# Other batch places left out in block 1's round, ScalarE takes the attention outputs out of PSUM, and the one-hot products of the expert decode are in bfloat16

**Profile.** One profiled execution on the slowest core, in us unless ns is written; L12 is line 12 of the kernel. 1 busy time (PEld: TensorE's weight loads), 2 busy tenths in 40 slices (PEclk: granted clock), 3 DMA queues, 4 the chain that ended last, 5 costly groups with the idle time before them and its releaser, 6 DMA issues.

```text
span 1788.2 us, 15589 instructions
## 1 busy us (share of the span) xinstructions
PE 1355.9 (76%) x4828; PEld 795.7 (44%) x4828; DVE 1319.7 (74%) x3007; ACT 389.0 (22%) x897; POOL 591.9 (33%) x518
## 2 busy tenths in 40 slices
PE   8998857988998776498788675888677776655554
PEld 7865653865664652144376232344464321111111
DVE  2514279778777388968767897889668979888887
ACT  0133121113432121355111222544101220000000
POOL 0000023324333133343343443435324446544440
PEclk9999988989999888698899987899889888777777
DMA  7544349989899977899999999999999999999995
GB/s 275 235 141 163 117 187 423 421 348 394 346 373 406 386 308 294 360 406 378 419 418 419 420 418 420 393 398 402 416 417 421 422 421 422 421 422 422 421 421 235
DMA packets 98979, 649.65 MB, mean 363 GB/s; under 512 B 10448, under 2 KB 11984, under 8 KB 23248
## 3 DMA queue, kind: packets, MB, share of 16 engines
q0 software_dynamic: 73728, 536.90, 73.3%
q1 hardware_dynamic: 25168, 111.76, 15.9%
HBM read 646.52 MB, written 2.10 MB: 363 GB/s over the span
## 4 chain that ended last, share of the span: by engine, by line
PE 39%; DVE 29%; DMA 24%; issue 4%; ACT 3%; POOL 1%; DVEq 0%; SPq 0%; POOLq 0%; ACTq 0%
DMA ring<-in_uv,idx 13%; PE psum L1409 11%; DVE ring L951 11%; PE psum L1219 9%; DMA proj<-in_w_chunks 6%; PE psum L1370 5%; PE psum L1204 4%; DVE y_dve L973 3%; DMA proj<-in_uv,idx 3%; DMA wbuf<-in_w_chunks 2%; PE psum L1275 2%; DVE proj L951 2%; PE psum L1337 2%; PE psum L1349 1%; PE psum L1304 1%
## 5 line engine op out<-in xcount | busy, mean ns | idle before, releaser
L640 POOL DMA_INDIRECT ring<-in_uv,idx x439 | 504.4, 1149 | 1051.8 <-PE psum L1409 676.7
L1409 PE MATMUL psum<-ring,proj 128*128 128x512 f32 x1108 | 595.6, 685 | 245.2 <-DVE proj L968 132.4
L951 DVE CUSTOM_DVE_ANT_0 ring<-ring,h 128x1024 f32<-128x1024 f32 x439 | 521.8, 1222 | 70.1 <-DMA ring<-in_uv,idx 66.3
L1409 PEld LDWEIGHTS psum<-ring,proj 128*128 128x128 f32 x1108 | 227.1, 215 | 575.8 <-issue 239.1
L1136 ACT ACTIVATE gelu<-dots 128x2 f32<-128x2 f32 x256 | 51.4, 203 | 824.2 <-DVE dots L951 823.8
L973 DVE SCALAR_TENSOR_TENSOR y_dve<-ring,wts,y_dve 128x1024 f32<-128x1024 f32 x162 | 207.4, 1280 | 2.0
L1409 PE MATMUL psum<-proj 128*128 128x512 f32 x172 | 102.4, 727 | 58.7 <-DVE proj L968 48.2
L1219 PE MATMUL psum<-wbuf,proj 128*128 128x256 f32 x576 | 131.3, 383 | 0.0
L640 POOL DMA_INDIRECT proj<-in_uv,idx x73 | 87.1, 1193 | 108.4 <-PE psum L1409 88.1
L1219 PEld LDWEIGHTS psum<-wbuf,proj 128*128 128x128 f32 x576 | 108.9, 192 | 20.7 <-issue 5.6
L773 DVE TENSOR_REDUCE negmax<-psum 128x1 f32<-128x512 f32 x64 | 42.7, 688 | 90.3 <-PE psum L1275 89.9
(11 more groups left out here) (175 smaller groups left out, 1398.7 us busy)
## 6 DMA issues: line engine op xcount, KB each, us to landing
wbuf<-in_w_chunks SPq DMA_DIRECT2D x28, 1024.0 KB, 20.1
proj<-in_w_chunks SPq DMA_DIRECT2D x26, 1024.0 KB, 18.6
ring<-in_w_in SPq DMA_DIRECT2D x17, 1024.0 KB, 9.9
wbuf<-in_w_in SPq DMA_DIRECT2D x12, 1024.0 KB, 9.1
ring<-in_w_chunks SPq DMA_DIRECT2D x10, 1024.0 KB, 5.0
ring<-in_uv,idx POOLq DMA_INDIRECT x439, 14.5
work<-in_w_chunks SPq DMA_DIRECT2D x16, 256.0 KB, 16.1
ring<-in_xT SPq DMA_DIRECT2D x4, 512.0 KB, 6.8
```

Of the source, the lines that this page charges most:

```text
L640: nc.gpsimd.indirect_dma_start(out=slot(n), out_offset=None, in_=uv_d, in_offset=bass.IndirectOffsetOnAxis(ap=idx[c % 2][:, i:i + 1], axis ...
L951: ins = v.tensor_tensor_reduce(out=u, in0=u, in1=h[B // BATCHES % 2][:], scale=1.0, scalar=0.0, op0=ALU.mult, op1=ALU.add, accum_out=dots[ ...
L1409: ins = t_.matmul(bank[j][:], diag_of(n), slot(n)[:, D + j * 512:D + (j + 1) * 512], start=False, stop=False, skip_group_check=True)
```

**Timings so far.**

- median of 3 runs: 1787.2 us
- the profiled execution, its own time: 1790.02 us
- its span in the profile: 1788.2 us
- VectorE busy: 1319.7 us (74%)
- TensorE matmul busy: 1355.9 us (76%)
- ScalarE busy: 389.0 us (22%)
- gathers (software queue): 536.90 MB, 73.3% of 16 engines' span
- weights and the rest (hardware queue): 111.76 MB, 15.9%
- HBM traffic, mean: 363 GB/s

**Reference program.**

```python
proj = x @ w_in                                     # 1024 -> 4352 columns
ya = gqa_attention(rope(rms(qa)), rope(rms(ka)), va)        # 8 heads of 64
yb = rms_norm(diff_attention(rope(qb), rope(kb), vb)) * 0.8 # 4 heads of 128
merged = sigmoid(gA) * (ya @ w_proj_a) + sigmoid(gB) * (yb @ w_proj_b)
h = layer_norm(ALPHA * x + merged @ w_out)
# PEER
q = (h @ w_query).reshape(T, 8, 2, 128)
s = einsum('thid,hind->thin', q, sub_keys)          # 16 rows of 128 key scores
sv, si = top_k(s, 16)
cand = sv[:, :, 0, :, None] + sv[:, :, 1, None, :]
cv, ci = top_k(cand, 16)
experts = i1[ci // 16] * 128 + i2[ci % 16]          # i1, i2 are rows of si
u, v = u_table[experts], v_table[experts]           # 128 rows of each, per token
y = sum(gelu(h . u) * softmax(cv) * v)
out = layer_norm(ALPHA * h + y)
```

**Change tried.** Three edits. `USED` marks other places as used in block 1's round: two of the twenty now lie right behind `query0` and `keys0` (a G3 and a G2 place), and three instead of five lie behind `keys3`, among the selection. In the attention, the division by the softmax sum together with the copy out of PSUM, and for the differential heads the plain copy, are ScalarE activations and no longer VectorE instructions; VectorE keeps the reciprocal. The one-hot tiles `eq` and the index table `sif` of the decode are bfloat16; the comparison that writes `eq` still reads float32, and the sum over it still writes float32.

```diff
-DVE_STEPS = 210
+DVE_STEPS = 202
-USED = "-xxxxxxxxxxx--x-x--xx-x-x-x-x-x-"
+USED = "-xxxxxxxxxxx--x-xxxxx--x--x--x--"
-        eq = [W(n).rearrange("p (k a) -> p k a", a=TOPK) for n in range(2)]
+        eq = [work[:, n * 1024:n * 1024 + 512].bitcast(BF16).rearrange("p (k a) -> p k a", a=TOPK) for n in range(2)]
...
+        rsum_inverted = sem("rsum_inverted")
...                                                  # VectorE, attend
                 if 0 <= u < AH:
                     dve.wait_ge(probs_ready, b * NSM + u + 1)
-                    steps.alone(v.reciprocal(rs_inv[:, u:u + 1], rsum[:, u:u + 1]))
-                    dve.wait_ge(o_ready, b * UNITS + u + 1)
-                    v.tensor_scalar(yab[:, u * HD:(u + 1) * HD], o_bank(b, u)[:, 0:HD],
-                                    rs_inv[:, u:u + 1], None, ALU.mult).then_inc(o_taken, 1)
-                elif AH <= u < UNITS:
-                    dve.wait_ge(o_ready, b * UNITS + u + 1)
-                    c0 = AH * HD + (u - AH) * 2 * HD
-                    v.tensor_copy(yab[:, c0:c0 + 2 * HD], o_bank(b, u)[:, 0:2 * HD]).then_inc(o_taken, 1)
+                    v.reciprocal(rs_inv[:, u:u + 1], rsum[:, u:u + 1]).then_inc(rsum_inverted, 1)
...                                                  # decode, choose
-                sif = small(n, 6, SLOTS).rearrange("p (h i k) -> p h i k", h=4, i=2)
+                sif = small(n, 6, SLOTS // 2).bitcast(BF16).rearrange("p (h i k) -> p h i k", h=4, i=2)
...                                                  # ScalarE, head of attend
+                u = step - 3
+                if 0 <= u < AH:
+                    act.wait_ge(rsum_inverted, b * AH + u + 1)
+                    act.wait_ge(o_ready, b * UNITS + u + 1)
+                    a.activation(yab[:, u * HD:(u + 1) * HD], o_bank(b, u)[:, 0:HD], ACT.Copy,
+                                 scale=rs_inv[:, u:u + 1]).then_inc(o_taken, 1)
+                elif AH <= u < UNITS:
+                    act.wait_ge(o_ready, b * UNITS + u + 1)
+                    c0 = AH * HD + (u - AH) * 2 * HD
+                    a.activation(yab[:, c0:c0 + 2 * HD], o_bank(b, u)[:, 0:2 * HD], ACT.Copy).then_inc(o_taken, 1)
```

**After the run.** The kernel now needs 1.4% more time.

| | before | after |
|---|---|---|
| median | 1789.61 us (4 runs, 1785.9 to 1793.59) | 1814.11 us (4 runs, 1811.96 to 1816.01) |
| ratio to before | | 1.0136, 95% interval 1.0108 to 1.0164 |
| profiled execution, its own time and its span | 1790.02 and 1788.2 us | 1814.0 and 1812.2 us |
| VectorE busy | 1319.7 us | 1306.7 us |
| ScalarE busy | 389.0 us | 398.8 us |

The change made the kernel 24.5 us slower, although VectorE has 13 us less to do.

What follows compares the result with a forecast made beforehand. The prediction took the gathers to bind from about 750 us, VectorE setting the pace between 600 and 750 us. Its terms, 11 + 2.4 + 1.2 + 2 - 4 = 12.6 us gained, gave 1774.6 us, range 1764 to 1785.

Steps and rivals of the forecast that it cites:

- twelve a block leave VectorE, but TensorE and ScalarE pace the attention too, so I count 2 us: Attention: copies of 0.28 us each leave VectorE, counted as a gain of 2 us for blocks 0 and 1 together.
- The strongest way to the other side: Weights 10.5 us later, ScalarE's work before exponentials adding 7 us over 24 attention steps: about 1788 us; no chance of its own.
- From about 750 us on the gathers bind, and VectorE work saved there buys nothing: From about 750 us the DMA engines are full (share 1.02), so what counts is how early block 1's round ends.
- The new places: Block 1's round: two places move from behind keys3 into VectorE's idle time in the query stage, 11 us gained.
- The idle 21.1 us ahead of the top-16: Query stage: VectorE idles for lack of key scores; some 17.5 us of moved work fit barely into it.
- the 11 us: Two places behind keys3, about 5.5 us each, leave the stretch in which VectorE is full.
- The contention that was feared, 4 us: Query stage: eight gathers pulled in, 19 us of DMA against 8.5 us free, compete with query weights; 4 us taken off.
- The bfloat16 products: Products take about half of 1.225 us: 2.4 us for four in block 1's round, 1.2 us for two before the first gather.
- the 1.2 us before the first gather: Gain from two shorter bfloat16 products ahead of the first gather, counted in full.
- The takes' term: Attention copies moved from VectorE to ScalarE: a gain of 2 us for blocks 0 and 1 together.

**Why the prediction was wrong.**

The main cause of the measured 1.0136 is the order of ScalarE's instructions in the attention. The change put the take of an attention output out of PSUM at the head of ScalarE's step, ahead of the copy of the transposed probabilities and of the exponentials. With the same takes behind the exponentials the kernel took 1781.07 us instead of 1814.11 us; the takes were busy for 14.4 us in one and 14.5 us in the other, and waited 3.6 us in one and 125.9 us in the other.

Point by point:

- **The step that failed: "twelve a block leave VectorE, but TensorE and ScalarE pace the attention too, so I count 2 us".** It counted what leaves VectorE and took the sign from that. Measured: the takes on ScalarE cost 32 us when they are the only change (1820.77 us against 1788.67). ScalarE runs the copy and the exponentials of a step only after the take that stands ahead of them, as the chain of the changed kernel shows, so the exponential of step n now waited for the product with V of three steps back, which TensorE does behind the scores and the transposes of later heads. In a differential head's step the chain grew from 3.74 to 7.00 us; 2.16 of these 3.26 us are TensorE itself, at a granted clock of 0.50 instead of 1.00 once its pauses had grown (the first of them 3.03 us, where it had been 0.52). The Trainium skill, "TensorE: Matmul & The Clock Gate", Part 1, "What's actually happening", names two states of the array, idle at 1.2 GHz and busy at 2.4 GHz. This trace agrees on the two levels: one product with V took 0.84 us at a granted clock of 1.00 and 1.61 us at 0.50. But the lower level also held while TensorE counted as busy for 5.38 of 7 us.
- **The strongest way to the other side**, given for a result of about 1788 us, did name the new work ahead of each exponential, but priced the instruction, 0.3 us in 24 steps, and not what it has to wait for. That gave 7 us for blocks 0 and 1; block 0 alone lost 11 us.
- **"From about 750 us on the gathers bind, and VectorE work saved there buys nothing"** fits the work saved and misled for work delayed. The kernel with everything but ScalarE's takes was 4.8 us ahead at the end of block 0's experts and 6.0 us at the last end, so little was won later. But against the same takes behind the exponentials the attentions of blocks 2 and 3 lost 6.3 and 9.7 us, and the DMA share over them was 0.90 and 0.91 instead of 0.94 and 0.98: I read that as slots that came free later than the DMA engines could fill them. How much of that runs through the gelus that queue behind a waiting take was not isolated. And block 0's 11 us, lost before the first gather, were for the most part not made up later: with the wrong order in block 0 alone the kernel took 11.0 us more by the medians (12.9 by the ratios, 8.4 in the profiled executions).
- **The new places: right in sign and mechanism, mis-sized.** Forecast: 11 us less 4 for contention. Alone they won 3.2 us (ratio 0.9982, 0.9969 to 0.9994). The idle 21.1 us ahead of the top-16 did vanish, and the five extra sums took 6.5 us of them, as forecast. What the 11 us left out is that a batch pulled into the gap brings its own waits: with all of the change but ScalarE's takes, VectorE waited 6.5 us for gathers that had not landed (0.1 us before), and 5.0 us more for the gelu. The contention that was feared, 4 us, didn't show on the query weights, for which TensorE waited 7.4 us, against 7.8 before; the late gathers, with the DMA share at 1.01 from 600 to 650 us, fit it.
- **The bfloat16 products: size nearly right, place half wrong.** Forecast: 2.4 us for four in block 1's round and 1.2 us for two ahead of the first gather. Each took 692 instead of 1228 ns, 0.54 us less, where 0.6 was forecast, and they won 2.4 to 2.9 us. The Trainium skill, "VectorE: DVE Perf Modes", "The perf-mode tier table", has tensor_tensor twice as fast in bfloat16 and tensor_reduce never faster than in float32. The trace agrees in kind, with 1.8 times for the product at this size, and the reduction over the bfloat16 tile stayed at 1220 ns. But the 1.2 us before the first gather were not on the path: the decode ends at ScalarE's exponential, and VectorE's wait for it in block 0 grew from 0.17 to 1.23 us, as the timeline shows; POOL's first gather started at 251.38 us before and at 251.52 us with the shorter products. First the kernel before:

```profile
248.23 1.22 DVE L934 TENSOR_REDUCE work<-work 128x64 f32<-128x1024 f32 x1
249.62 0.22 DVE L938 TENSOR_REDUCE gsum<-cv 128x4 f32<-128x64 f32 x1 [0.17 <-ACT cv L1131]
```

Then the kernel with the products in bfloat16 and the takes behind the exponentials:

```profile
247.31 1.22 DVE L929 TENSOR_REDUCE work<-work 128x64 f32<-128x1024 bf16 x1
249.76 0.22 DVE L933 TENSOR_REDUCE gsum<-cv 128x4 f32<-128x64 f32 x1 [1.23 <-ACT cv L1136]
```

Without the takes, the forecast sum was 10.6 us and the kernel with everything but them won 6.1 us (ratio 0.9966 of 1789 us; 1783.5 us): the range, 1764 to 1785 us, would have held that. The takes' term, set at a gain of 2 us and worth a loss of some 30, decided the result. Whether the takes are better on ScalarE or on VectorE when well placed stays open: 1781.07 and 1783.5 us, with intervals that overlap (0.9937 to 0.9968, and 0.9953 to 0.9978).

**What to carry to other kernels.**

When work moves to another engine, price its place in that engine's queue before its duration: list what it waits for, and ask whether anything that feeds the next step stands behind it. Here 48 instructions of 0.3 us cost 33 us at the head of a step and nothing at its end. A take that only frees a buffer belongs behind the work that the other engines are waiting for; where it has to stand ahead, the value it needs belongs ahead of long work in the queue that makes it (worth 7 us here). Filling an idle gap ahead of a wait gains the gap less all that the filling itself does and waits for.

**What the runs showed of the hardware that was not expected.**

TensorE's clock stayed at 0.50 over a whole window from 151 to 158 us in which TensorE counts as busy for 5.38 of 7 us; the kernel before had 5.68 us of 7 busy at 1.00. The busy time at 0.50 is itself longer, as each matmul is (0.84 us of product with V became 1.61). Before that window TensorE had stood still for 3.03 us; with the reciprocal moved ahead of the long combination it had stood still for 1.62 us, and the clock from 151 to 158 us was 0.50 as well. A longer chain in a loop of this kind was paid for twice: of the 3.26 us that a step gained, 1.1 us were the work and issue time added to the chain and 2.16 us the slower matmuls. This is block 0 alone. In the attentions of blocks 1 and 2 the mean granted clock was the same with the take at the head of the step and behind the exponentials (0.94 and 0.87), so the 2.9 and 6.3 us that they lost are waiting and not the clock. In block 3 it was 0.83 and 0.87, and the clock's part of the 9.7 us lost there was not isolated.
